# Weights streamed by two queues near the end, with places filled and late sums taken in another order

**Profiler page.** The page is one execution under the profiler, slowest core; times in us unless marked ns, Lnnn a source line. Parts: engine busy times, 40 slices in busy tenths (PEclk is TensorE's granted clock), DMA queues, the critical chain, the costliest instruction groups (busy, mean ns, idle before and its releaser), DMA issues.

```text
span 349.5 us, 4617 instructions; the slowest of 8 cores (346.7 to 349.5 us)
## 1 busy us (share of the span) xinstructions
PE 321.3 (92%) x1899; PEld 191.4 (55%) x1899; DVE 154.8 (44%) x273; ACT 91.3 (26%) x176; POOL 12.1 (3%) x13
## 2 busy tenths in 40 slices
PE   5969999999999999989999899999997999995756
PEld 0437787776667933474359679984336533321212
DVE  4344647774998663369544366133133111100002
ACT  2551324323365732352330511111301100000000
POOL 0100000200000030005000000000000000000000
PEclk9996999999999999999999998999998799999998
DMA  7999999999999999999999699999999999999993
GB/s 191 316 321 346 344 339 348 283 360 319 327 348 343 339 348 339 341 350 330 339 324 317 220 309 345 334 349 332 342 353 349 337 354 313 313 342 347 336 292 134
DMA packets 17225, 112.81 MB, mean 323 GB/s; under 512 B 2183, under 2 KB 2823, under 8 KB 4276
## 3 DMA queue, kind: packets, MB, share of 16 engines
q1 hardware_dynamic: 16992, 112.20, 95.8%
q10 hardware_dynamic: 212, 0.32, 0.4%
HBM read 112.18 MB, written 0.33 MB: 322 GB/s over the span
## 4 chain that ended last, share of the span: by engine, by line
PE 72%; DMA 23%; ACT 2%; DVE 1%; issue 1%; SPq 1%; ACTq 0%; DVEq 0%
DMA wraw<-in_stream 23%; PE ps L1387 17%; PE ps L1337 11%; PE ps L1338 10%; PE ps L1339 10%; PE ps L1439 3%; PE ps L1323 2%; PE ps L1299 2%; PE ps L1575 2%; PE ps L1450 1%; PE ps L1409 1%; PE ps L1647 1%; PE ps L1533 1%; PE ps L1420 1%; PE ps L1605 1%
## 5 line engine op out<-in xcount | busy, mean ns | idle before, releaser
L1337 PE MATMUL ps<-uhi,wparts 128*128 128x512 f32 (+1 forms) x96 | 36.8, 384 | 3.1 <-DVE ulo L945 3.1
L974 DVE COPY ybuf<-ps 128x512 f32<-128x512 f32 x13 | 9.0, 692 | 66.8 <-PE ps L1387 65.3
L1387 PE MATMUL ps<-wraw,ust 128*64 128x512 f32 x160 | 37.0, 596 | 0.0
L1338 PE MATMUL ps<-ulo,wparts 128*128 128x512 f32 (+1 forms) x96 | 34.7, 362 | 0.0
L1339 PE MATMUL ps<-uhi,wparts 128*128 128x512 f32 (+1 forms) x96 | 34.7, 361 | 0.0
L1387 PE MATMUL ps<-wraw,hdn 128*64 128x512 f32 x112 | 27.0, 615 | 8.2 <-DMA wraw<-in_stream 8.2
L1387 PE MATMUL ps<-wraw,u 128*64 128x512 f32 x128 | 30.4, 612 | 2.7 <-DMA wraw<-in_stream 2.7
L896 DVE TENSOR_TENSOR wparts<-wraw,wparts 128x512 fp32r<-128x512 f32 x40 | 28.2, 732 | 6.3 <-ACT wparts L670 6.1
L670 ACT CAST wparts<-wraw 128x512 fp32r<-128x512 f32 x40 | 23.2, 618 | 24.3 <-DMA wraw<-in_stream 12.3
L1337 PEld LDWEIGHTS ps<-uhi,wparts 128*128 128x128 f32 x96 | 18.4, 192 | 14.6 <-issue 11.4
L1387 PEld LDWEIGHTS ps<-wraw,ust 128*64 128x64 f32 x160 | 11.5, 136 | 19.9 <-issue 19.9
(11 more groups left out here) (291 smaller groups left out, 505.8 us busy)
## 6 DMA issues: line engine op xcount, KB each, us to landing
wraw<-in_stream SPq DMA_DIRECT2D x101, 1024.0 KB, 19.8
xT<-in_xT SPq DMA_DIRECT2D x4, 512.0 KB, 8.0
wraw<-in_stream SPq DMA_DIRECT2D x4, 512.0 KB, 32.3
wraw<-in_stream SPq DMA_DIRECT2D x1, 768.0 KB, 26.8
stage<-toeplitz_rows SPq DMA_DIRECT2D x4, 96.0 KB, 21.0
wraw<-in_stream SPq DMA_DIRECT2D x1, 256.0 KB, 24.7
out_own<-obuf SPq DMA_DIRECT2D x2, 128.0 KB, 1.8
cst<-in_cst SPq DMA_DIRECT2D x1, 230.0 KB, 3.9
```

Of the source, the lines that this page charges most:

```text
L974: V.tensor_copy(ybuf[:, e % 2, :], ps[:, BANKS[b], :]).then_inc(y_copied, 1)
L1337: T.matmul(o, ah, bh, start=start, stop=False)
L1338: T.matmul(o, ah, bl, start=False, stop=False)
L1387: last = T.matmul(ps[side * OWN:(side + 1) * OWN, BANKS[b], :], st[:, row if k0 is None else k0 + k, :], wraw[q][:, c0:c0 + PN], start=row ...
```

**Timings so far.**

| what | before |
| --- | --- |
| median of 3 runs | 351.08 us (350.82 to 352.15) |
| profiled execution | 351.18 us, span of its slowest core 349.5 us |
| spans of the cores | 346.7 to 349.5 us |
| TensorE busy | 321.3 us (92%) |
| VectorE busy | 154.8 us (44%) |
| ScalarE busy | 91.3 us (26%) |
| moved by DMA | 112.81 MB, mean 323 GB/s |
| weight items, issue to landing | 19.8 us median |

**Task.**

```python
ada = silu(c) @ w_ada + b_ada                       # 1024 -> 6 x 1024: shift, scale, gate, twice
u = rms_norm(x, norm1_g) * (1 + scale1) + shift1
proj = u @ w_in                                     # attention q/k/v, mLSTM q/k/v/o/i/f, two gates
att = merge(dilated_attention(q, k, v, group) for three groups of 4 heads)
h = rms_norm(mlstm_chunkwise(mq, mk, mv, log_i, log_f)) * sigmoid(mo)
y = (sigmoid(g_att) * (att @ w_att_out) + sigmoid(g_ml) * (h @ w_ml_out)) @ w_out
x = x + gate1 * y
u2 = rms_norm(x, norm2_g) * (1 + scale2) + shift2
out = x + gate2 * (square(relu(u2 @ w_ff1)) @ w_ff2)
```

**Modification.** x comes in two transfers with 8 KB a partition in place of four with 4 KB, and cst is issued by ScalarE's queue. Three "a" items stand elsewhere in the stream, one place ("heads") is added, the panels at which four places count as free are moved, five small tensors have other addresses, and the late sums stand elsewhere in VectorE's program. Items 89, 91, ... 103 (counted from 0) are issued by ScalarE's queue, at the places in its program that the diff shows; the others stay with SyncE. begin_item holds the wait and the issue that stood in SyncE's loop. Cut to its core:

```diff
-a a ga ga ga ga gb v0 v0 gb a a mv0 mv0 mv1 mv1 gb at a a a """ + " ".join(ORDER[nth("at", 1):])).split():
+a a ga ga ga ga gb v0 v0 gb a a a a a mv0 mv0 mv1 mv1 gb at """ + " ".join(ORDER[nth("at", 1):])).split():
...
+SHARED = 88
+LATE_SUMS = [nth("qa", 2), nth("mo", 0) - 0.7, nth("mo", 0) - 0.4] + [nth("gb", 0) - f for f in (0.7, 0.5, 0.3)] + [
+    nth("v0", 0) - 0.6, nth("v0", 0) - 0.4]
...
-    return nth("qb", 1) if a == NB else nth("mo", 0) if a < NB + 3 else nth("gb", 0) if a < NB + 5 else nth("mv0", 0)
+    return LATE_SUMS[a - NB]
...
-        (80, -1, "free", nth("gb", 0)), (191.125, -1, "early", nth("qb", 0)), (160.125, nth("gb", 0), "mscores", nth("gb", 3)),
+        (80, -1, "free", nth("gb", 0)), (191.125, -1, "early", nth("qb", 0)), (160.125, nth("v0", 0) - 0.2, "mscores", nth("gb", 3)),
+        (191.125, nth("mo", 0) - 0.5, "heads", nth("ml", 0)),
...
-        (144.125, nth("mo", 0), "scores", nth("gb", 1)), (152.125, nth("qb", 2), "k0_norm", nth("gb", 1)),
-        (128.0625, END["ga"], "g0", NP + 2), (80, END["v0"], "v0", NP + 2),
+        (144.125, nth("mo", 0) - 0.5, "scores", nth("gb", 1)), (152.125, nth("qb", 2), "k0_norm", nth("gb", 1)),
+        (128.0625, nth("gb", 0) - 0.1, "g0", NP + 2), (80, END["v0"], "v0", NP + 2),
...
+        def begin_item(eng, n):
+            q = PLACE[n]
+            if TENANT[n] is not None:
+                taken_up(eng, TENANT[n])
+            elif q >= RING:
+                event = LATE[q - RING][2]
...
+                elif event in ("scores", "heads"):
+                    eng.wait_ge(scores_done, 1)
...
+            if n < NS - HALVED:
+                eng.dma_start(wraw[q][:], stream[n]).then_inc(landed[q], 16)
...
-            sp.dma_start(cst[:], cst_in).then_inc(cst_landed, 16)
-            for d in range(0, DC, 2):
-                sp.dma_start(xT[:, d:d + 2, :], xT_in[:, d:d + 2, :]).then_inc(x_landed[d // 2], 16)
+            for m in range(2):
+                half = slice(m * DC // 2, (m + 1) * DC // 2)
+                sp.dma_start(xT[:, half, :], xT_in[:, half, :]).then_inc(x_landed[m], 16)
             for n in range(NS):
...
+                if n < SHARED or n % 2 == 0:
+                    begin_item(sp, n)
...
+            act.dma_start(cst[:], cst_in).then_inc(cst_landed, 16)
...
+            taken_back(act, "heads")
             gate("gb", sigB)
...
+            for n in (89, 91, 93, 95):
+                begin_item(act, n)
             for j in range(NFF):
                 act.wait_ge(turn_read, TURN[f"f{j}"] + 1)
...
                 A.activation(hdn[:, j % 2], relu[:], ACT.Square).then_inc(hdn_ready, 1)
+                for n in ((97, 99), (101,), (103,), ())[j]:
+                    begin_item(act, n)
...
-            late_sum(NB + 3)
-            late_sum(NB + 4)
+            for a in range(NB + 3, NB + 6):
+                late_sum(a)
...
             g_copy(0)
+            for a in range(NB + 6, NA):
+                late_sum(a)
...
-            for a in range(NB + 5, NA):
-                late_sum(a)
             g_copy(1)
```

More of the change, by code:

```diff
@@ L313, in block_kernel @@
     qn = at("qn", 193.125, [P, NG + 1, AH, OWN])
[L314 to L317, removed]
+    pT1 = at("pT1", 174.125, [P, 2, P])
+    pT2 = at("pT2", 175.125, [OWN, 2, P])
+    sqj = at("sqj", 172.125, [P, MLH // 2, DV])
+    sigA = at("sigA", 187.125, [P, DC, OWN])
     scaled = at("scaled", 195.125, [P, DC, OWN])
@@ L386, in block_kernel @@
         cst_landed = sem("cst_landed")
-        x_landed = [sem(f"x{i}_landed") for i in range(DC // 2)]
+        x_landed = [sem(f"x{i}_landed") for i in range(2)]
         oh_landed = sem("oh_landed")
@@ L562, in taken_back @@
                     taken_up(eng, max(n for n in range(NS) if PLACE[n] == RING + k))
+        def begin_item(eng, n):
[4 more added lines that the diff above has]
+                event = LATE[q - RING][2]
+                if event in ("free", "early"):
+                    pass
+                elif event == "mscores":
+                    eng.wait_ge(mscores_done, TT)
+                elif event == "sums":
+                    eng.wait_ge(x_sumsq, DC // 2)
+                elif event == "conv":
+                    eng.wait_ge(conv_summed, 4)
+                elif event == "silu":
+                    eng.wait_ge(mk_ready, 4)
+                elif event == "v1":
+                    block_done(eng, "v1")
+                elif event == "k0_norm":
+                    eng.wait_ge(k0_normed, AH)
+                elif event in ("scores", "heads"):
+                    eng.wait_ge(scores_done, 1)
+                elif event == "g0":
+                    eng.wait_ge(g_done, 4)
+                elif event == "v0":
+                    block_done(eng, "v0")
+                elif event == "g2":
+                    eng.wait_ge(g_done, 12)
+                elif event == "nq":
+                    eng.wait_ge(nq_done, 1)
+                elif event == "mv1":
+                    block_done(eng, "mv1")
+                else:
+                    eng.wait_ge(ada_turned, NF + 2)
+            if n < NS - HALVED:
+                eng.dma_start(wraw[q][:], stream[n]).then_inc(landed[q], 16)
+            else:
+                cut = PE_ELEMS // 4 * (3 if n == NS - 1 else 2)
+                eng.dma_start(wraw[q][:, 0:cut], stream[n, :, 0:cut]).then_inc(landed[q], 16)
+                eng.dma_start(wraw[q][:, cut:], stream[n, :, cut:]).then_inc(rest_landed[n - NS + HALVED], 16)
         block = ctx.enter_context(nc.Block())
@@ L677, in _ @@
             for e in range(DC // 2):
-                act.wait_ge(x_landed[e], 16)
+                act.wait_ge(x_landed[e // 2], 16)
                 if e >= 2:
```

**Outcome.** New time over old: 1.0256, so slower.

The change takes 359.36 us (median of 5 runs, 358.77 to 361.73), the kernel before 350.92 us beside it: 1.0256 of before, 95% interval 1.0223 to 1.029. It is slower by 8.4 us, where 3.1 us faster had been forecast.

What follows compares the result with a forecast made beforehand. The prediction took transfers to bound the kernel: 351.1 us less 2.9 us from the stall at 188 to 202 us and 0.2 us at the start, nothing for the second queue, gives 348.0 us, range 345.6 to 350.8 us.

Steps and rivals of the forecast that it cites:

- 3.1 us faster: Whole kernel: forecast to fall from 351.1 to 348.0 us, with chance 0.74 for faster by over 0.5%.
- bound by its transfers: Whole kernel: each core moves 112.8 MB, and DMA engines idle for long only from 188 to 202 us.
- transfer idle time taken out from 188 to 202 us: Stall at 188 to 202 us: removing its idle DMA time should reach the end, about 2.9 of 3.6 us recovered.
- the sum: Whole kernel: 351.1 less 2.9 us for the stall and 0.2 us at the start, giving 348.0 us.
- The 3.6 us of idle time: From 188 to 202 us: DMA share 0.74, counted as 14 x 0.26 = 3.6 us idle, about 2.9 us recoverable.
- two "a" items moved ahead of mv0: Weight stream: two more items put ahead of mv0, among the changes expected to recover about 2.9 us together.
- The second queue sends the same bytes through engines that are full, so I give it nothing: Items issued through ScalarE's queue: same bytes through full engines, so no gain or loss counted, 0 us.
- The gain of 0.2 us at the start: Start: SyncE has fewer issues ahead of the weights while the same bytes must move, estimated at 0.2 us gained.
- The adverse way that I named: Second square of relu: ScalarE waits to issue items 97 and 99, TensorE waits about 6 us for hdn; about 353 us, unlikely.
- "Slower": Whole kernel: the outcome of slower by over 0.5%, given a chance of 0.09.
- the rivals: Alternatives: ScalarE held up before its second square, about 353 us; stall only moves elsewhere, about 350.5 us; no separate chances.

Runs made afterwards that it cites:

- the last two experiments: Against the kernel before: its start with only items 89, 91, 93, 95 on ScalarE's queue, 0.9995; one queue, x in two transfers, cst on SyncE, 0.9962.

**Why the prediction was wrong.**

- The main cause: a second queue, which the prediction had given nothing, changed the order in which the weight items land, and TensorE was left with work that it could no longer do under the transfers (9.1 us behind the last landing in place of 4.9 us, in the median over the cores). Between two kernels that differ in the second queue alone it is 5.6 of 361 us; a late start adds about 4.4 us.
- That the kernel is bound by its transfers, and that transfer idle time taken out from 188 to 202 us would be won, was right. There the DMA share rose from 0.74 to 0.99. With the start and the single queue of before, and only the new places, stream order and late sums left, the kernel took 0.9905 of the time before (0.9864 to 0.9946), where the sum had 0.8% for it (2.9 of 351 us). That the size fits so well is partly luck. The 3.6 us of idle time were those of the slowest core, the others had 0.6 to 2.2 us, and nearly the same kernel on another chip (one queue, x in two transfers) took 0.9962. The prediction also counts two "a" items moved ahead of mv0; the diff moves three, and nothing in the sum hangs on it.
- "The second queue sends the same bytes through engines that are full, so I give it nothing" is the step that failed. The bytes stayed the same and the engines were full, but the order of landing changed. SyncE's queue was many items deep, ScalarE's empty; from 285 to 320 us the two moved 5.82 and 5.51 MB in 803 and 805 packets, so item 89 landed 31 us ahead of item 88, and item 94, which TensorE needs before the last nine, came at 334.0 us in place of 316.1. TensorE then had ten panels in a row, until 353.9 us, while the last item landed at 345.1 us. On the slowest core 12.0 us were left behind the last landing in place of 4.5 us, and the span grew by 7.6 us; 1.7 of the 12.0 us come from the granted clock, which fell to the lower level (1.2 GHz) after the wait for item 94. In the median over the eight cores 9.1 us were left in place of 4.9 us. The Trainium skill, "DMA: Bandwidth & Descriptors", section "Queues, rings and completion order", says that each DMA engine takes turns between the queues that have work. The two equal shares agree with it.
- With the start of before, two queues gave 1.0061 of the time before and one queue 0.9905 on the same chip, 1.56% or 5.6 us of its 361.15 us. It is not the number of overtaking items: with only the last four (97, 99, 101 and 103) on the second queue it was still 1.0058. With only four earlier ones (89, 91, 93 and 95) there, which all land before the last eight are needed, 4.5 to 4.6 us were left behind the last landing on all cores, as with one queue, and the time was 0.9995 on another chip, on which one queue with x in two transfers took 0.9962. What costs most is that the very last items land ahead of those needed before them.
- The gain of 0.2 us at the start had the wrong sign. I counted fewer issues on SyncE and did not ask what moves behind what on the other queue. cst went ahead of oh on ScalarE's queue, both beside 2 MB of x: oh, which TensorE's first product needs, was there at 11.8 us in place of 4.3, cst at 9.3 in place of 4.7. TensorE began w_ada 6.8 us later, was then busy without a break, and the transfers ran dry from 88 to 106 us (DMA share 0.76, before 0.99), 4.3 us, more than the 3.6 us that had been idle at 188 us. With all weights on one queue the changed start took 1.003 of the time before in a single run, against 0.9905 with the start of before, about 4.4 us. With all weights on one queue, cst back on SyncE's queue and x still in two transfers, oh was there at 4.5 us and the share was 1.00.
- The adverse way that I named, ScalarE held up before its second square while it waits for the places of items 97 and 99, did not happen: ScalarE had issued both by 289.1 us, and the second square ran at 291.77 us, in place of 291.48 us. "Slower" came by a way that I had not listed, and a chance of 0.09 for it was too low, for the order of landing was in neither the sum nor the rivals.
- The parts add up to about -0.95% (places), +1.56% (queue) and +1.2% (start), +1.8% in all, on a chip where the whole change was not run; on its own chip it measured +2.56%. Why that is 0.7% more stays open. The clock that fell after the wait for item 94 (1.7 us, 0.5%) is a candidate; no run isolates it.

**What to carry to other kernels.**

A prefetch stream that is many transfers deep is best kept on one queue: a queue that is empty beside it gets an equal share at once (803 and 805 packets here), and its items overtake. If a part must go to a second queue, it should not be the items used last: the last four cost about 1.5% here, four earlier ones about 0.3%, which is within the noise. Whether two queues of equal depth would do no harm was not tried. Total bytes say nothing of all that; read in which order the items land, and how much work is left behind the last one, and read it on all cores. The same holds at the start: before moving a small transfer to another queue, see which first instruction waits for what then stands behind it.

**What the runs showed that was not expected.**

- On the chip with the lower granted clocks the transfers ran dry in yet another place. With start and queue put back, on the chip where the kernel before took 361.15 us, TensorE was busy through 224 to 245 us, and the DMA share there was 0.69, although 188 to 202 us was full:

```profile
188.00:202.00 14.00, 14.00 (x114) 11.98 (x111) 10.67 (x10) 0.54 (x2) 0.00 (x0) 1.00 1.01 350
224.00:245.00 21.00, 21.00 (x188) 18.58 (x188) 4.44 (x11) 2.51 (x8) 0.00 (x0) 0.99 0.69 238
```

  The core's mean granted clock was 0.924 over the run. All eight cores have the gap, and on the whole it is smaller where the clock was higher: a share of 0.82 to 0.84 on the three cores at 0.935, 0.944 and 0.954, 0.62 to 0.72 on the five at 0.924 to 0.940. On the chip of the last two experiments, with all weights on SyncE's queue and cst there too, and a clock of 0.976, the same stretch had a share of 0.98. This fits a kernel that is bound by transfers only as long as TensorE keeps up, but no run changed the clock alone.
- Two queues with work had equal turns in packets and not in bytes. From 4 to 8 us each ended 116 packets, but SyncE's queue, with 8 KB rows of x, moved 211 GB/s and ScalarE's, nearly all 1,840 byte rows of cst, 47 GB/s (bytes of the packets that ended then, over 4 us). Near the end, where both had 8 KB rows, 803 and 805 packets were 5.82 and 5.51 MB. A small transfer with short rows is slow beside a large one, and what stands behind it on its queue waits.
- TensorE starving from 280 to 300 us cost little with the four early items: 0.9995 of before, against 0.9962 for one queue on the same chip (x in two transfers there). It was fed late, but caught up by the last items, which came in order.
